# Hybrid attention block with conv feed-forward: low parts of the up and down weight slabs all on VectorE

### What is the reference?

```python
D_MODEL, SEQ, D_FF, CONV_WIDTH = 1024, 1024, 2816, 3      # all float32
# h is the output of the first layer norm: (SEQ, D_MODEL)
# [a, b] = causal depthwise conv3(h @ W_up)      W_up:   (1024, 2 * 2816)
# out = LN(alpha * h + W_down( silu(a) * b ))    W_down: (2816, 1024)
```

### What does the change do?

Every low part of a split slab is now VectorE's; the list that gives GpSimd its share is empty of them. GpSimd keeps the products and the low parts of `f`. The high parts, the places and the order of the plan are the same.

```diff
 MIX_LOW = []
 _by = {"v": 0, "p": 0}
 for _m, _slab in enumerate(MIXED):
-    _turn = _m % 2 if UP_SLAB <= _slab < DOWN_SLAB + 8 else _m % 3 == 1 if _slab > DOWN_SLAB + 7 else 0
-    _e = "p" if _turn else "v"
+    _e = "v"
     _by[_e] += 1
     MIX_LOW.append((_e, _by[_e]))
```

### What did one profiled run look like?

The page is one execution under the profiler, slowest core; times in us unless marked ns, Lnnn a source line. Parts: engine busy times, 40 slices in busy tenths (PEclk is TensorE's granted clock), DMA queues, the critical chain, the costliest instruction groups (busy, mean ns, idle before and its releaser), DMA issues.

```text
span 519.3 us, 10835 instructions; the slowest of 8 cores (508.9 to 519.3 us)
## 1 busy us (share of the span) xinstructions
PE 457.4 (88%) x3654; PEld 427.1 (82%) x3654; DVE 338.9 (65%) x533; ACT 262.7 (51%) x509; POOL 83.4 (16%) x80
## 2 busy tenths in 40 slices
PE   1999999989899999999999999994997877766982
PEld 0888688879899999998999999993987766655972
DVE  2357689675664564426887862224799999998642
ACT  3346898155544553466245331015777667765603
POOL 0001000000000000000000000010465666655400
PEclk9999999999999999999999999997899999996995
DMA  6981301493777666254202047992798878787401
GB/s 174 291 268 50 80 3 42 119 315 93 210 216 223 208 173 228 88 164 122 74 9 82 20 144 208 324 336 106 207 305 268 241 236 228 236 244 240 154 2 40
DMA packets 26005, 87.90 MB, mean 169 GB/s; under 512 B 2736, under 2 KB 4912, under 8 KB 25952
## 3 DMA queue, kind: packets, MB, share of 16 engines
q1 hardware_dynamic: 23856, 85.21, 54.0%
q10 hardware_dynamic: 2096, 2.00, 1.6%
HBM read 86.67 MB, written 0.52 MB: 168 GB/s over the span
## 4 chain that ended last, share of the span: by engine, by line
PE 66%; DVE 16%; issue 8%; DMA 5%; ACT 3%; POOL 1%; DVEq 1%; SPq 0%; ACTq 0%; POOLq 0%
PE psum_all L749 12%; PE psum_all L651 12%; PE psum_all L652 11%; PE psum_all L653 11%; PE psum_all L746 10%; DVE conv_v L1549 5%; PE psum_all L753 5%; DMA raw<-w_own 2%; DVE conv_g L1549 2%; DVE u_sum L1353 2%; DMA raw_r<-w_own 2%; DVE s_max L1446 1%; PE psum_all L922 1%; DMA raw<-xT 1%; DVE f_b L1557 1%
## 5 line engine op out<-in xcount | busy, mean ns | idle before, releaser
L1212 POOL TENSOR_TENSOR mix_lo_latent<-raw,mix_hi_latent 128x768 bf16<-128x768 f32 (+1 forms) x7 | 14.8, 2116 | 304.5 <-ACT mix_hi_latent L958 304.5
L651 PE MATMUL psum_all<-x_hi,ws_hi 128*128 128x512 f32 x112 | 44.7, 399 | 11.5 <-DVE ws_lo L1251 11.5
L746 PE MATMUL psum_all<-parts,mix_hi_own 128*128 128x260 f32 x240 | 36.9, 292 | 10.3 <-DVE mix_lo_own L1344 10.0
L1549 DVE SCALAR_TENSOR_TENSOR conv_v<-u_sum,par_sb,conv_v 128x128 f32<-128x128 f32 x44 | 44.2, 1004 | 2.6 <-DVE conv_v L1549 0.5
L652 PE MATMUL psum_all<-x_hi,ws_lo 128*128 128x512 f32 x112 | 44.2, 395 | 0.0
L653 PE MATMUL psum_all<-x_lo,ws_hi 128*128 128x512 f32 x112 | 44.1, 393 | 0.0
L746 PEld LDWEIGHTS psum_all<-parts,mix_hi_own 128*128 128x128 f32 x240 | 31.0, 188 | 12.6 <-issue 12.5
L651 PE MATMUL psum_all<-att_hi,ws_hi 128*128 128x260 f32 x128 | 36.8, 287 | 1.6 <-DVE q_rope L1421 1.6
L652 PE MATMUL psum_all<-att_hi,ws_lo 128*128 128x260 f32 x128 | 36.2, 283 | 0.0
L653 PE MATMUL psum_all<-att_lo,ws_hi 128*128 128x260 f32 x128 | 36.2, 283 | 0.0
L651 PEld LDWEIGHTS psum_all<-x_hi,ws_hi 128*128 128x128 f32 x112 | 21.4, 191 | 17.0 <-issue 12.6
(11 more groups left out here) (285 smaller groups left out, 1313.8 us busy)
## 6 DMA issues: line engine op xcount, KB each, us to landing
raw<-w_own SPq DMA_DIRECT2D x88, 512.0 KB, 5.1
raw_r<-w_own SPq DMA_DIRECT2D x46, 512.0 KB, 6.8
raw<-xT SPq DMA_DIRECT2D x8, 512.0 KB, 7.4
raw<-w_win SPq DMA_DIRECT2D x7, 512.0 KB, 6.0
raw<-x_tok SPq DMA_DIRECT2D x7, 512.0 KB, 4.0
raw_parts<-w_own SPq DMA_DIRECT2D x5, 512.0 KB, 4.7
own_x<-xT ACTq DMA_DIRECT2D x1, 520.0 KB, 17.2
pos_i<-pos ACTq DMA_DIRECT2D x1, 512.0 KB, 10.4
```

Source lines behind the costliest of these rows:

```text
L651: pe.matmul(ps_out, w_h, m_h, start=start, stop=False)
L746: pe.matmul(ps(t)[:, 0:2 * width], mix_hi[place][:, b, :], mixed[k][0], start=k == 0, stop=False)
L1212: nc.gpsimd.tensor_tensor(mix_lo[MIX_PLACE[m]][:, 0:n, :], mix_raw(s), mix_hi[MIX_PLACE[m]][:, 0:n, :].bitcast(F32), ALU.subtract).then_in ...
L1549: V.scalar_tensor_tensor(dst[:, :], u[:, tap:OWN + tap], prm("conv_w", (2 - tap) * 2 * FT + fc), dst[:, :], ALU.mult, ALU.add).then_inc(sm ...
```

### How fast was the old version?

| | |
|---|---|
| median of 3 runs | 518.49 us (517.35 to 518.93) |
| the profiled execution, slowest core | span 519.3 us |
| TensorE (PE) busy | 457.4 us (88%) |
| VectorE (DVE) busy | 338.9 us (65%) |
| ScalarE (ACT) busy | 262.7 us (51%) |
| GpSimd (POOL) busy | 83.4 us (16%) |
| mean granted TensorE clock, slowest core | 0.968 |

### What happened to the run time?

New time over old: 0.970, so faster.

The kernel after took 502.68 us (median of 4 runs, 501.98 to 503.58), the kernel before beside it 518.11 us: ratio 0.970 (95% interval 0.968 to 0.972). The change saves 15.4 us, where 9 us were forecast and 505.0 us was the low end of the range.

What follows compares the result with a forecast made beforehand. VectorE was taken to bound the up projection, at 4.50 us a round against TensorE's 3.62 us. Some 19 rounds at 0.4 us (7.6 us) plus 1.4 us at the stage's end gave 518.5 - 9 = 509.5 us, range 505.0 to 515.0 us.

Steps and rivals of the forecast that it cites:

- The direction and the mechanism: Up projection: VectorE sets the pace; a slab on GpSimd costs it 1.50 us, the same slab on VectorE 0.95 us.
- The rival in which the convolution steps stay long: Up projection: something other than GpSimd holds conv_v, 0.95 us added to each of 19 rounds, 536.5 us; chance of slower 0.08.
- the term for GpSimd's operations on f: Up projection: GpSimd's small multiplications and subtractions for f meet other VectorE work, an estimated 0.15 us added a round.
- the added slab: Up projection: the low part of a slab moved to VectorE adds 0.95 us per round.
- The number of rounds: Up projection, about 376 to 462 us: some 19 rounds at 0.4 us saved each, 7.6 us.
- The end of the stage: End of the up projection, f trailing TensorE: GpSimd slab stall goes, 1.4 us counted; little changes in the down projection.
- TensorE's floor: Up projection: TensorE runs a tile in 1.81 us when nothing holds it, 3.62 us a round of two.

### Why was the prediction right in kind and too small?

**Main cause.** In the up projection VectorE sets the pace, and every second slab's low part, a subtraction of 768 columns on GpSimd, held VectorE's next convolution steps until it was done: a pair of steps on a value tile (conv_v) that takes 0.80 us took 2.31 us. With the slab on VectorE the hold of 1.51 us goes and a subtraction that takes 0.87 us of its time comes. A round of two output tiles fell from 4.50 to 3.71 us. That is shown by a run: the kernel after with an added GpSimd subtraction of 768 columns, into a tile that nobody reads, had rounds of 5.25 us and took 533.1 us in place of 502.7 us. With 384 columns the rounds were 4.63 us. The round grows by as long as GpSimd's operation lasts (1.54 us for 1.59 us, 0.92 us for 0.96 us). In the kernel before with GpSimd filling its up slabs' low parts with zeros in place of subtracting, the pair took 0.79 us and the kernel 499.2 us, 21.0 us less than the kernel before beside it.

The Trainium skill, "GPSIMD Engine Reference", section Specifications, says that GpSimd's SBUF interfaces are shared with VectorE, with contention for VectorE instructions that have two SBUF inputs. The trace agrees for the convolution steps and the subtractions, which have two (0.80 against 2.31 us; 0.95 against 1.22 us in the kernel with the added subtraction). By the Trainium skill, "GPSIMD Engine Reference", section Engine selection, a two-input elementwise operation is about twice as slow on GpSimd; this trace has 1.83 us against 0.95 us for 768 columns.

**The direction and the mechanism** were forecast as they are: VectorE sets the pace, GpSimd holds it, moving the slab saves more than it costs. The rival in which the convolution steps stay long, at 536.5 us, fell.

**The step that failed: the term for GpSimd's operations on f.** The prediction took 1.50 us off a round for the hold, put 0.95 us back for the slab, and added 0.15 us a round for the small products and subtractions that GpSimd keeps, as they would meet other VectorE work. They cost VectorE nothing measurable: they now fall on its slab subtractions, and there GpSimd is the one that waits. The product's mean grew from 0.49 to 0.98 us, while the subtractions on VectorE kept their 0.95 us. And the pair of steps on a gate tile (conv_g), on which the product fell before, came down from 0.86 to 0.71 us from start to start. So the term was -0.15 us, not +0.15 us; over 19 rounds these 0.30 us are 5.7 us, the largest part of the miss.

**A term taken too large: the added slab.** It was counted as its duration, 0.95 us; back to back it takes 0.87 us from start to start. With both corrected the round loses 0.79 us where 0.40 us were forecast.

**The number of rounds.** The forecast for the up stage was 19 rounds of 0.40 us, 7.6 us. Nineteen rounds at 0.79 us are 15.0 us; the up stage gave 16.3 us by the median of the cores, since more rounds than these shortened: of the 21 distances between value tiles all but the first did, the last one from 4.00 to 2.97 us.

**The end of the stage: a gain that was given back.** The prediction counted 1.4 us saved in the stall in which TensorE waits for f, and no change in the down projection. The stall gave 2.3 us (7.98 to 5.67 us), but the down projection and the end of the kernel lost 3.4 us. TensorE's granted clock falls to 1.2 GHz in the stall and stays there for 10.2 us in both kernels (on all cores before, on seven of eight after). Of this, 2.9 us fell on TensorE's work before and 7.4 us after, by the median of the cores, and the 16 matmuls that sum the last layer norm's squares took 3.3 us in place of 2.4 us. The one core after whose clock was back 2.9 us behind TensorE's return took 44.0 us from there to the end, the others 46.1 to 46.8 us. With the down slabs alone on VectorE the same 3.5 us were lost, and the whole kernel gained only 2.1 us; with the up slabs alone, 12.3 us. What decides when the low stretch begins is not settled.

**The sum.** 16.3 + 2.3 - 3.4 = 15.2 us, against 15.4 us measured. Against the forecast of 9.0 us the 19 rounds gave 7.4 us more, the other rounds 1.3 us, the stall 0.9 us, and the part behind the stall took 3.4 us off. This loss was not foreseen, and by luck it brought the time closer to the forecast.

**TensorE's floor was read too high**, 3.62 us a round. The kernel with the zeros, in which TensorE hardly waited (39.96 us busy of 40), took 3.12 us: the 1.81 us a tile, read where TensorE seemed to work without a hold, had a wait in it. This did not change the time, as VectorE stayed above both.

### What carries over to other kernels?

When VectorE sets the pace and both engines read two tiles of SBUF, a GpSimd operation isn't free parallel work: count up to its whole length on VectorE's time, and move it if VectorE does it in less. Look for VectorE instructions whose duration jumps with no idle time before them, and see whether they end when a GpSimd operation ends. Small GpSimd operations are best placed so that they start while VectorE is in a long operation: then GpSimd waits.

### What was not expected of the hardware?

- The hold goes both ways, and whoever is first keeps going: GpSimd's 128-column subtraction on f took 0.98 us beside a VectorE subtraction that stayed at 0.95 us, while VectorE's single 128-column step took 1.84 us behind a GpSimd subtraction of 1.83 us.
- A fill of 768 bf16 columns with zeros on GpSimd lasted 0.74 us and left the conv_v pair beside it at 0.79 us, but VectorE's cast beside it took 0.48 us and ended 0.08 us after the fill.
- VectorE's sum of the two halves, with one input in PSUM and one in SBUF, took 0.29 us beside GpSimd's product (409.98 us in the kernel after) and ended before it: it wasn't held.
- A cast on VectorE, with one input, is held as well: 0.47 us beside GpSimd's operation on f in the kernel with the added subtraction of 768 columns, against 0.22 us in the kernel after.
- The stretch at 1.2 GHz around the stall lasted 10.2 us in both kernels, though the stall was 2.3 us shorter in one; there more of it fell on work.
